# Expert stage of a two-block transformer: other places for the small expert's folds, bottom copies and picks, paired down rows, earlier spare rows

### What is the reference?

```python
def moe_swiglu(x, w_router, w_gate, w_up, w_down):
    ...
    logits = (xf @ w_router).astype(jnp.float32)
    top_val, top_idx = lax.top_k(logits, TOP_K)
    top_w = jax.nn.softmax(top_val, axis=-1)
    gates = jnp.einsum('nk,nke->ne', top_w, jax.nn.one_hot(top_idx, N_EXPERTS, dtype=jnp.float32))
    out = jnp.zeros_like(xf)
    for e in range(N_EXPERTS):
        h = jax.nn.silu(xf @ w_gate[e]) * (xf @ w_up[e])
        out = out + gates[:, e:e + 1].astype(xf.dtype) * (h @ w_down[e])
```

### What was edited?

Five things differ.

- A down load takes 256 adjacent rows and gives each partition two adjacent ones (8 KB in one run), instead of two blocks of 128 rows with one row of each for every partition. The transposes of the hidden rows take every second column so as to match.
- The small expert's units stand at places 9, 15, 21, 28, 34, 40 and 46 instead of 9, 15, 21, 27, 33, 39 and 45.
- The second fold of a small unit comes behind the second down piece instead of the first, and ACT makes the second bottom copy and the silu ahead of the casts that the last up piece frees.
- DVE makes an expert's picks in the middle of the unit instead of at its end, and the product of a big unit ahead of the subtractions that the last up piece frees.
- The spare rows of `x_d` and `f_d` are written behind the first norm instead of behind the third, and the first 256 rows of `f_d` in the expert stage, behind the first indirect read.

```diff
--- before.py
+++ after.py
@@ -257,8 +257,16 @@
     return src[128 * k0:128 * k1, :].rearrange("(k p) c -> p k c", p=128)
 
 
+def row_pairs(src, r):
+    return src[r:r + 256, :].rearrange("(p k) c -> p (k c)", k=2)
+
+
 def whole(d):
     return d
+
+
+def flat(d):
+    return d.rearrange("p a b -> p (a b)")
 
 
 def program(nc, p, out):
@@ -623,8 +631,8 @@
     COL = {0: 0, 1: 1, 2: 2, 3: 3, 4: 4, 5: 5, 7: 6, SMALL: 7}
     BEGINS = [0, 1, SMALL, 2, 3, 4, 5, 7]
     UNITS = [(s, g) for s in COL if s != SMALL for g in range(7)]
-    for g_ in range(7):
-        UNITS.insert(9 + 6 * g_, (SMALL, g_))
+    for g_, n_ in enumerate((9, 15, 21, 28, 34, 40, 46)):
+        UNITS.insert(n_, (SMALL, g_))
     PREPARE = {}
     for n_, (s_, g_) in enumerate(UNITS):
         if s_ < 5 or s_ == 5:
@@ -648,8 +656,8 @@
         e, g = (UNITS if W_ is W else STEPS)[n]
         mine = []
         for g2 in range(2):
-            src = chosen_rows(W_, "moe_w_down", e, lambda w, k=4 * g + 2 * g2: rows_of(w, k, k + 2))
-            mine += W_.chunk((2, 1024), [(whole, src)], [one(i) for i in range(2)])
+            src = chosen_rows(W_, "moe_w_down", e, lambda w, r=512 * g + 256 * g2: row_pairs(w, r))
+            mine += W_.chunk((2, 1024), [(flat, src)], [one(i) for i in range(2)])
         return mine
 
     def moe_table(W_):
@@ -880,6 +888,8 @@
         gp.dma_start(X, p["x"].rearrange("o (a p) d -> p (o a) d", p=128)).then_inc(*up("x_again", 0, by=16))
         gp.wait_ge(*at("rows", 0, 1))
         gp.wait_ge(*at("lo_x", 0, 1, 1))
+        for d in (x_d, f_d):
+            gp.dma_start(d[T:, :], X[:, 0, :]).then_inc(*up("spare_away", 0, by=16))
         gp.wait_ge(*at("band_out", 0))
         for i, rows in enumerate(band_rows):
             gp.dma_start(bias[16 * i:16 * i + 16], rows).then_inc(*up("bias", 0, by=16))
@@ -892,9 +902,7 @@
                 gp.wait_ge(*at("p_turned", "w", i - TURNS))
             gp.tensor_copy(probs("w", i, len(u[0]), u[1])[:, :, u[1]], swa_sinks(u)).then_inc(*up("sink", i))
         gp.wait_ge(*at("rows", 2, 0))
-        for d in (x_d, f_d):
-            gp.dma_start(d[0:T, :].rearrange("(a p) d -> p a d", p=128), X).then_inc(*up("x_away", 0, by=16))
-            gp.dma_start(d[T:, :], X[:, 0, :]).then_inc(*up("x_away", 0, by=16))
+        gp.dma_start(x_d[0:T, :].rearrange("(a p) d -> p a d", p=128), X).then_inc(*up("x_away", 0, by=16))
         gp.wait_ge(*at("lo_x", 2, 0, 1))
         gp.wait_ge(*at("gathered", 0, 1))
         ln_rows(N4.gb, 1, 1, 3)
@@ -925,6 +933,7 @@
                 gp.wait_ge(*at("y_out", before))
             r = slice(0, 64 if e == SMALL else 128)
             gp.indirect_dma_start(f_d, bass.IndirectOffsetOnAxis(N4.ids[r, e:e + 1], 0), N4.ys[r, :], None, compute_op=ALU.add).then_inc(*up("y_out", e, by=16))
+        gp.wait_ge(*at("spare_away", 0))
         gp.wait_ge(*at("x_away", 0))
         out_before = None
         for n in range(NS + 1):
@@ -934,6 +943,9 @@
                     out_before = e
             for e, _ in prepared(n, "picked"):
                 rows_in(e, BEGINS[BEGINS.index(e) - 1])
+                if e == 1:
+                    gp.dma_start(f_d[0:T, :].rearrange("(a p) d -> p a d", p=128), X).then_inc(*up("f_away", 0, by=16))
+                    gp.wait_ge(*at("f_away", 0))
                 if e == 3:
                     gp.wait_ge(*at("cos", 1))
                     gp.dma_start(HN.g[0], bcast(p["norm_g_2"][0], 128)).then_inc(*up("h_gain", 0, by=16))
@@ -1863,7 +1875,8 @@
                 pe.wait_ge(*at(o + "hh", n))
                 claim(6)
                 for j in range(4):
-                    k = tr(bank[6][:, j * 128:(j + 1) * 128], N4.hh[:, n % 2, j * 128:(j + 1) * 128])
+                    c = 256 * (j // 2) + j % 2
+                    k = tr(bank[6][:, j * 128:(j + 1) * 128], N4.hh[:, n % 2, c:c + 255:2])
                 k.then_inc(*up(o + "h_turned", n))
                 busy[6] = (o + "lo_h", n)
 
@@ -2048,7 +2062,7 @@
                         else:
                             k = mm3(bank[b][:, :], sl(N4.hT[n % 2], ALL, j), wh, g == 0 and j == 0, g == 6 and j == 3)
                     k.then_inc(*up("used", x))
-                    if j == 0 and between:
+                    if j == 1 and between:
                         between()
                 if g == 6 and e != SMALL:
                     busy[4], busy[5] = ("y_hi", e, 0), ("y_hi", e, 1)
@@ -2923,11 +2937,12 @@
                 for e, hf in prepared(n, "gather"):
                     gather(e, hf)
                 if n < NS:
-                    for x in gu[n][4:8]:
+                    for x in gu[n][4:7]:
                         after(x)
                     if small:
                         bottom(n, 1)
                         silu(n)
+                    after(gu[n][7])
                 if n > 2:
                     tick()
                 if n:
@@ -3619,7 +3634,7 @@
             if gi:
                 out_proj(T_dn[gi - 1])
         out_proj(T_dn[-1])
-        residual_norm(1, N2.gb, N2.P, (at("half", "ffn"), at("used", T_dn[-1][-1])))
+        residual_norm(1, N2.gb, N2.P, (at("half", "ffn"), at("used", T_dn[-1][-1])), at("spare_away", 0))
 
 
         def attend(units, n0, st, bq, bo, mask, evac, scale, ready=None, d=0):
@@ -4058,11 +4073,17 @@
                     ids(0)
                 for s, _ in prepared(n, "picked"):
                     ids(s)
+                for s, _ in prepared(n, "picks"):
+                    picks(s)
                 if n < NS:
-                    for x in gu[n][4:8]:
+                    for x in gu[n][4:6]:
                         after(x)
-                    if e != SMALL:
+                    if n == 0:
                         product(n)
+                    after(gu[n][6])
+                    if n and e != SMALL:
+                        product(n)
+                    after(gu[n][7])
                 if n > 2:
                     tick()
                 if n:
@@ -4072,8 +4093,6 @@
                 if n > 1:
                     down(n - 2)
                 next(ordering, None)
-                for s, _ in prepared(n, "picks"):
-                    picks(s)
 
             def last(between=None):
                 down(NS - 1, between)
```

### What does the profiler show before the change?

The page is one execution under the profiler, slowest core; times in us unless marked ns, Lnnn a source line. Parts: engine busy times, 40 slices in busy tenths (PEclk is TensorE's granted clock), DMA queues, the critical chain, the costliest instruction groups (busy, mean ns, idle before and its releaser), DMA issues.

```text
span 2128.2 us, 33032 instructions
## 1 busy us (share of the span) xinstructions
PE 2079.2 (98%) x12571; PEld 1796.9 (84%) x12571; DVE 1751.5 (82%) x2218; ACT 1508.4 (71%) x2035; POOL 394.5 (19%) x358
## 2 busy tenths in 40 slices
PE   9999999999999999999999999999999999999998
PEld 8898888877877887878888878879899888999887
DVE  6757766879999999999999999985699676689775
ACT  6644444667878888888888888866578855668964
POOL 1511000001002000000000000000658600277820
PEclk9999999999999999999999999999999999999999
DMA  8325856429999999999999999984656465655561
GB/s 288 101 72 140 278 186 184 164 101 360 345 354 387 393 387 395 393 386 394 385 394 393 386 395 389 387 303 149 195 180 188 159 228 179 190 173 179 172 214 60
DMA packets 297357, 564.34 MB, mean 265 GB/s; under 512 B 19600, under 2 KB 113576, under 8 KB 297192
## 3 DMA queue, kind: packets, MB, share of 16 engines
q1 hardware_dynamic: 285328, 527.60, 69.7%
q0 software_dynamic: 11760, 34.50, 5.7%
q10 hardware_dynamic: 104, 0.04, 0.0%
HBM read 548.32 MB, written 13.76 MB: 264 GB/s over the span
## 4 chain that ended last, share of the span: by engine, by line
PE 84%; DVE 7%; DMA 4%; ACT 3%; issue 2%; SPq 1%; ACTq 0%; POOL 0%; DVEq 0%
PE bank L1020 22%; PE bank L1022 22%; PE bank L1021 22%; PE bank L1622 4%; DMA raw<-in_moe_w_up_dram 3%; PE bank L1030 2%; PE bank L1623 2%; DVE parts L3231 2%; PE bank L2209 1%; PE bank L1201 1%; DVE fast L3231 1%; ACT parts L2342 1%; PE bank L1025 1%; PE bank L1026 1%; DMA raw<-in_moe_w_gate_dram 1%
## 5 line engine op out<-in xcount | busy, mean ns | idle before, releaser
L3231 DVE TENSOR_TENSOR parts<-raw,parts 128x1024 fp32r<-128x1024 f32 x701 | 848.1, 1231 | 263.3 <-ACT parts L2342 246.3
L2342 ACT CAST parts<-raw 128x1024 fp32r<-128x1024 f32 x701 | 728.8, 1047 | 395.3 <-PE bank L1022 301.4
L3231 DVE TENSOR_TENSOR fast<-raw,fast 128x1024 fp32r<-128x1024 f32 x302 | 359.3, 1217 | 19.5 <-ACT fast L2342 7.5
L2342 ACT CAST fast<-raw 128x1024 fp32r<-128x1024 f32 x302 | 312.7, 1051 | 68.7 <-PE bank L1022 57.3
L1020 PE MATMUL bank<-parts,cols 128*128 128x512 f32 x798 | 318.4, 399 | 2.8 <-DVE work L4005 2.1
L1022 PE MATMUL bank<-parts,cols 128*128 128x512 f32 x798 | 312.0, 391 | 0.0
L1021 PE MATMUL bank<-parts,cols 128*128 128x512 f32 x798 | 311.9, 391 | 0.0
L1020 PE MATMUL bank<-cols,parts 128*128 128x256 f32 x1040 | 300.7, 289 | 0.0
L1021 PE MATMUL bank<-cols,parts 128*128 128x256 f32 x1040 | 295.1, 284 | 0.0
L1022 PE MATMUL bank<-cols,parts 128*128 128x256 f32 x1040 | 295.0, 284 | 0.0
L1020 PEld LDWEIGHTS bank<-cols,parts 128*128 128x128 f32 x1040 | 199.4, 192 | 4.0 <-issue 2.0
(11 more groups left out here) (491 smaller groups left out, 3545.1 us busy)
## 6 DMA issues: line engine op xcount, KB each, us to landing
raw<-in_moe_w_gate_dram SPq DMA_DIRECT2D x112, 1024.0 KB, 10.9
raw<-in_moe_w_up_dram SPq DMA_DIRECT2D x112, 1024.0 KB, 10.5
raw<-in_moe_w_down_dram SPq DMA_DIRECT2D x112, 1024.0 KB, 10.7
raw<-in_w_in_dram SPq DMA_DIRECT2D x76, 1024.0 KB, 5.4
raw<-in_a_w_in_dram SPq DMA_DIRECT2D x11, 1024.0 KB, 11.7
raw<-in_ffn_w_gate_dram SPq DMA_DIRECT2D x11, 1024.0 KB, 5.3
raw<-in_ffn_w_up_dram SPq DMA_DIRECT2D x11, 1024.0 KB, 5.3
raw<-in_ffn_w_down_dram SPq DMA_DIRECT2D x11, 1024.0 KB, 5.0
```

Of the source, the lines that this page charges most:

```text
L2342: a.copy(dst[0], src).then_inc(*up(o + "hi", x))
L3231: v.tensor_tensor(dst[1], src, dst[0].bitcast(F32), ALU.subtract).then_inc(*up(o + "lo", x))
```

### What were the times without the change?

| | before |
|---|---|
| time, median of three (us) | 2129.09 |
| profiled execution: its own time / its span (us) | 2130.03 / 2128.2 |
| PE busy (us, share) | 2079.2, 98% |
| DVE busy | 1751.5, 82% |
| ACT busy | 1508.4, 71% |
| POOL busy | 394.5, 19% |
| data moved by DMA, mean rate | 564.34 MB, 265 GB/s |
| expert weights: loads of 1 MB, median us from issue to landing (gate, up, down) | 3 x 112; 10.9, 10.5, 10.7 |

### What was expected?

The prediction took PE, nearly full in the expert stage, as the bound and loads as second limit. Savings of 3.5 us (picks), 6.5 us (folds) and 1 us (pairs and spare writes) sum to 11 us: 2118 us, range 2111 to 2128.

### Did it help?

Faster: a run takes 0.60% less time than it did.

The changed kernel takes 2116.71 us (median of four runs, 2114.60 to 2117.61) against 2129.06 us (four runs, 2128.29 to 2129.68): ratio 0.9940, 95% interval 0.9924 to 0.9956, which is 12.4 us less by the medians.

What follows compares the result with a forecast made beforehand.

Steps and rivals of the forecast that it cites:

- PE's seven waits at the fold: Expert stage, 580 to 1400 us: PE loses 12.7 us in seven waits for ACT's bottom copy; 6.5 us goes.
- the copy moved ahead of the last cast and the fold moved one down piece on: Fold at 846.57 us: earlier copy and later fold give 3.0 us against the 2.42 us PE stands.
- loads are the second limit: Small units, expert stage: loads already at 395 GB/s, so part of the 12.7 us returns as waits for weights.
- 1 us for the pairs of down rows: Expert stage: 8 KB runs instead of 4 KB in down loads, with the earlier spare writes, save 1 us together.
- 3.5 us for the picks: Expert stage at 587.10 us: PE's 3.47 us wait for DVE's picks goes, taken as 3.5 us.
- the transposes of every second column double: Hidden rows' transposes: 0.60 us for four doubles, 56 units lose 34 us, about 2152 us; one chance in ten.

### Why the forecast of 2118 us held, and what was mis-sized in it

The kernel went from 2129.06 to 2116.71 us. The main cause is that PE stands still less in the expert stage. Between two equal points, the first transposes of the stage and those of the last but one expert unit, the profiled executions took 959.3 us before and 947.6 after. Of these 11.6 us, 9.3 are stops of PE (20.97 us, then 11.66), and 2.3 are busy time, where a granted clock that no longer falls outweighs dearer transposes. Three parts of the change share the gain, and none gets there alone: ACT's earlier bottom copy with the later fold, the down rows in 8 KB runs, and DVE's earlier picks and product. Put back one at a time in the changed kernel they cost 7.0, 5.3 and 5.3 us; alone in the kernel before they brought 5.5, 6.4 and 6.0. The first three numbers are good to some 4 us each, so that every part has a share but none is shown to be the largest. The earlier spare rows (0.9937 of before without them, 0.9940 with them) and the other places of the small expert's units (0.9941 with the old ones) have no measurable share.

Below, the head of the stage is what lies between its first transposes and those of expert 1's second half of rows, and the body what lies between these and the last but one unit.

- **The step: PE's seven waits at the fold, 12.7 us, and one of 3.5 us for the picks can go, but of the first only 6.5 us.** Right, and near: the waits at the folds are 5.0 us afterwards, so 7.7 went, and with copy and fold back in the old order they were 11.1 us and the kernel 7.0 us slower.
- **The step: the copy moved ahead of the last cast and the fold moved one down piece on, 3.0 us, cover the 2.42 us that PE stands at one fold.** Only half right. Second folds still wait 0.34 to 0.37 us, and the longer waits are now at the first fold of a unit, up to 1.66 us, behind a cast that a load held 0.70 us. The old order by itself also makes less than the 2.42 us: with nothing but the longer runs the seven waits were 6.4 us, and that fold waited 0.73. With the longer runs and the earlier picks they were 11.1 us, so the old order costs more where ACT runs late, and only some of that lateness is traced to loads.
- **The step: loads are the second limit and take a part back.** Right. With half of the small expert's bytes left out the changed kernel was 9.4 us faster by the ratios (2108.24 us); no fold was left in its list of waits, and PE's stops in the stage fell from 11.66 to 6.43 us. They take it back by another way than the forecast said, though: not as PE's wait for weights, but through ACT, whose waits for loads are 124.2 us where they were 21.7, at the first fold. ACT's waits for PE fell from 115.7 to 23.1 us at the same time, so the 124.2 us are a sign of who sets the pace and no cost of that size.
- **The step: 1 us for the pairs of down rows (8 KB runs instead of 4 KB) and the earlier spare writes together.** This is the term that was mis-sized. The pairs cost 5.3 us when taken back and brought 6.4 us alone; the writes brought nothing that can be measured. The forecast took 395 GB/s for what full stretches show (they show up to 394) and left it at that, but it was a ceiling of 4 KB runs. From 700 to 1400 us the loads came at 391 GB/s before, and at 391 too with copy and fold alone, where ACT waited 129.9 us for them. With a third of the bytes in 8 KB runs it was 394 GB/s, some 0.8% more, and 0.8% of 800 us that wait for their loads would be some 6 us, an estimate. The page "DMA: Bandwidth & Descriptors" of the Trainium skill (Why small descriptors are slow) has a fixed cost of about 3 cycles for each packet on a bus of 32-byte beats; an estimate from it, 3 in 131 against 3 in 259 for a third of the bytes, is 0.4%. The measured 0.8% is more than that and decides.
- **The step: 3.5 us for the picks.** Too little as a cost, since the old order of picks and product also held the first unit (a stop of 2.07 us instead of 1.43) and since both stops drew a low clock behind them. The head of the stage became 5.4 us shorter in spite of a new wait of 1.16 us for the gathered rows. But 3.1 us of it came back in the body, both in the kernel before with picks and product moved alone (body 805.0 instead of 801.9 us) and in the changed kernel against the one without that part (795.7 against 792.6). That an earlier start meets loads that are not there yet fits this, but is argued. The old place of the picks cost more than the one stop in another run: with copy and fold alone PE stood three more times behind DVE in the body, 5.4 us together.
- **The rival: the transposes of every second column double and cost 34 us.** They did not: four take 0.63 instead of 0.60 us, and big units follow each other in 16.83 instead of 16.79 us, 2 us for 56 of them. The page "SBUF — State Buffer" of the Trainium skill (Door 1: The DMA port swizzle) states lines of 16 bytes that give full rate from two hits in a line on, and four float32 as how far one can stride for free. A stride of two agrees with that here to within 0.01 us a transpose.
- **The clock was not in the sum.** Before, PE's granted clock fell to its lower level (1.2 of 2.4 GHz; windows of 5 us at 0.66, 0.69 and 0.77) behind stops of 2.07, 3.47 and 1.91 us, 5.15 us of lost clock in the stage; the changed kernel's longest stop there is 1.66 us and it lost none. So a stop cost more than its length. It is no fixed rule: stops of 2.42, 2.98 and 2.50 us at 847, 946 and 1243 us before drew no fall. Over all executions the mean granted clock was 0.992 to 0.993 before and 0.996 after, which is some 8 us of lost clock (an estimate, 0.004 of 2117 us); 5.15 us of it lies in the stage in the two profiles.

That the forecast sum came to 11 us and the measurement to 12.4 is therefore partly luck: too little for the pairs, nothing for the clock, and no account of what the earlier start gives back.

One thing stays open. The part behind the stage took 719.5 us in the one profile of the kernel before and 715.4 to 717.0 us in those of all ten others. The clock fell there to 0.54 before (5.15 us of lost clock, none in the changed kernel), behind the same two stops of 1.30 and 1.17 us; in two of the ten others it fell there too, by 1.7 us of lost clock each. Each part alone measured 5.5 to 6.4 us faster while its stage was only 1.4 to 4.8 us shorter, which would fit a part behind the stage that is usually slower before. The clocks of the other executions settle only half of it. Over three times 17 executions the mean clock before was 0.992 to 0.993, and 0.992 in the profiled one, so that this one lost about what is usual. With copy and fold alone it was 0.993 over twelve executions, hardly more, while the profiled one had 0.994; so the short part behind the stage in its profile need not be usual.

For the same reason it is not shown whether the three parts help each other. By the stage in single profiles they do: 1.4, 4.8 and 2.3 us alone add up to 8.5, against 11.6 with all. By the measured times it is the other way: 5.5, 6.4 and 6.0 us alone add up to 17.9, against 12.8 with all by the ratio, and the intervals just allow a plain sum.

### What carries over to other kernels?

Where a second engine or the loads run within one or two per cent of the first, a wait that is taken away is worth its length only as far as the loads can follow, and even a small gain in the rate of loads (here 0.8% from longer runs) is worth a try. A wait for one engine's order can hide a load: before putting it down to the order of an engine's work, look whether that engine was itself held by a load just ahead of it. When waits are moved, see what the engines wait for in total before and after, since a wait may only change its name. And at the start of a stage with a new, long chain of small operations, look for the one that PE waits for once: here it cost its own length and the clock behind it, and it was a matter of order alone.

### What did the runs show of the hardware?

- Loads of 1 MB to 128 partitions: with one third of them in runs of 8 KB instead of 4 KB (the others stay at 2 KB) a saturated stretch of 700 us went from 391 to 394 GB/s, and putting the 4 KB runs back gave 391.
- PE's granted clock fell to its lower level in the expert stage at stops of 1.88 to 3.88 us, in seven of the eleven profiles, a fall taking about 1.7 us of clock (3.4 us at a stop of 3.88 and at one of two of 3.47 us), and did not fall at others of up to 2.98 us.
- A transpose that reads every second float32 of its rows costs 0.01 us more than one that reads adjacent ones (0.63 against 0.60 us for four).
